# Mixture-of-experts stage: out-of-bounds row numbers for unused slots, skipped by the indirect gather and scatter

## The chip, the cores and the metric

The kernel runs on one core of one Trainium2 chip, with nothing else on the chip. The metric is the device time of one execution in microseconds (us), as the median of the runs shown. An engine is named as the profile names it: PE (matrix products), PEld (its weight loads), DVE, ACT and POOL (elementwise work), SP (which only issues transfers here). Transfers that SP issues stand in queue q1, those that POOL issues in queue q0; both are carried by the same 16 DMA engines.

## What is computed

One step of a two-layer model on 384 tokens (128 context and 256 latent ones) of width 1024. Each layer has a mixer stage (three token mixers, a merge, a layer norm), and then the stage that the change touches, a mixture of 16 experts of which every token uses two:

```python
_, idx = lax.top_k(jnp.where(in_grp, biased, -jnp.inf), TOP_K)       # 2 of 16 experts per token
w = w / jnp.sum(w, axis=-1, keepdims=True)
gates = jnp.sum(jax.nn.one_hot(idx, N_EXPERTS) * w[..., None], axis=1)
act = jax.nn.silu(einsum('nd,edf->nef', tok, w_gate)) * einsum('nd,edf->nef', tok, w_up)
out = einsum('nef,efd->nd', act * gates[..., None], w_down)
```

The expert weights are 16 x 3 matrices of 2 MB in each layer, 96 MB (MB of 1024 KB).

## The kernel before

The dense stages of a layer stream their weights through a ring of three 2 MB buffers and come before the expert stage. The change is in the expert stage, which runs once a layer and works in **turns**.

**A turn** takes two experts, 64 slots each, so that the 128 slots lie on the 128 partitions: the first expert's on 0 to 63, the second's on 64 to 127. A slot holds one token that has chosen the expert; an expert's tokens fill its slots from the lowest on. Experts are paired into eight fixed pairs. A pair with an expert of more than 64 tokens takes further turns on the same weights. The number of turns is found out at run time. With the inputs of the reference, its routing gives these used slots (first expert + second expert) for each turn:

| layer | turns 0, 1, 2, ... | used in all |
|---|---|---|
| 0 (9 turns) | 30+55, 12+63, 36+43, 42+27, 45+56, 64+64, 28+43, 43+25, 42+50 | 768 of 1152 |
| 1 (11 turns) | 14+21, 11+24, 19+34, 5+34, 64+64, 36+16, 64+64, 63+64, 0+1, 31+59, 53+27 | 768 of 1408 |

In layer 0 turns 5 and 6 are on one pair, in layer 1 turns 4 and 5, and turns 6, 7 and 8.

**Which rows move.** Per turn, PE multiplies a one-hot matrix of slots against `chosen_by` (`slots`, line 1022), which gives for each slot its token's number, gate weight and home row, and zeros for a slot that is not used. DVE copies these (`slots_in`, line 2300; `back_set`, line 2315) into `row_index` and `row_home`, one number per partition. POOL then issues two indirect transfers, each of 128 rows of 4 KB, 512 KB: the **gather** (line 1400) reads the rows `row_index` of `token_rows` in memory into `rows_in`, and the **scatter** (line 1426) writes the result `oe` to the rows `row_home` of `expert_rows`. Before the change an unused slot has token number 0, so it gathers row 0, and its home is the larger of 0 and the partition's number, so it is scattered to one of 128 rows that nobody reads.

**The order of a turn.** POOL's loop (line 1415) handles, in iteration n: wait for the down weights of this turn's pair and for the gate weights of the next turn's (`ready`, line 1405), gather for turn n+2, scatter of turn n, then `ready` for the next turn's up weights (line 1406 is the wait, behind which PE waits for the weights). The loop gathers once past the last turn: that gather is for an empty turn, and no slot of it is used. The last turn's result is not scattered but added through a matrix product (`back`, line 1085, with `hott`, line 2385). So there are 9 + 11 + 2 = 22 gathers and 8 + 10 = 18 scatters.

PE's turn is: transposes of the gathered rows (line 1032), gate and up products (line 1043), down products (line 1064). SP loads the pair's weights (line 1146) as twelve transfers of 1024 KB: two experts x (gate, up, down) x two halves, j = 0 to 5. Each has one buffer only, so a load for the next pair is issued when PE has used the buffer's content for the last time. When all scatters of the layer have landed, SP reads `expert_rows` back (line 1223, six transfers of 512 KB, queued behind the last weights), and DVE adds them up (line 2391) for the layer norm.

Of the kernel before, what the change touches and what calls it, by code (L numbers as in the profile page):

```python
# [23 lines left out]
ALU = mybir.AluOpType  # L24
# [94 lines left out]
def program(nc, a, consts, y_prompt, y_sample, new_gdn, new_gla, new_k, new_v):  # L119
# [5 lines left out]
    with ExitStack() as ctx:  # L125
# [5 lines left out]
        def sem(name):  # L131
            if name not in sems:
                sems[name] = ctx.enter_context(nc.semaphore(name))
            return sems[name]
# [97 lines left out]
        def col(at, n):  # L232
            return small[:, at:at + n]
# [140 lines left out]
        def expert_part(l, j, u):  # L374

            half = CHUNK_W // 2
            if j < RING:
                at = (dense_end[l] + j) % RING * CHUNK_W + u * half
                return ring[:, at:at + half]
            return ((xt_gla[:, 2 * half:3 * half], s_gla[:, :]), (qkvp[:, 1536:1536 + half], xt_gla[:, 0:half]),  # L380
                    (xt_gla[:, half:2 * half], proj[:, 0:half]))[j - RING][u]

        def made(eng, name, n, k=0):

# [843 lines left out]
        def _(pool):  # L1228
# [57 lines left out]
            for l in range(DEPTH):  # L1286
# [8 lines left out]
                def ln_params(which):  # L1295
                    if which:
                        pool.wait_ge(sem("x_ready"), (l * 2 + which) * T)
                    else:
                        pool.wait_ge(sem("branch_normed"), l * 3 + 3)
                    for i, name in enumerate(("ln_g", "ln_b")):  # L1300
                        pool.dma_start(lnp[:, i * D:(i + 1) * D], a[name][l, which].partition_broadcast(P)).then_inc(sem("ln_in"), 16)
# [84 lines left out]
                for name, v, dst in (("dk", dkv, new_k), ("dv", dvv, new_v)):  # L1386
                    drained(pool, (name, l, 0))
                    pool.dma_start(dst[0, l].rearrange("s h d -> s (h d)"), v[:, 0, :]).then_inc(sem("kv_out"), 16)
                ln_params(0)
                for t in range(T):  # L1390
                    drained(pool, ("htok", l, t, 1))
                    pool.dma_start(token_rows[l][t * P:(t + 1) * P, :], htok[:, t, :]).then_inc(sem("rows_out"), 16)
                pool.wait_ge(sem("rows_out"), 16 * T * (l + 1))
                before = before_layer(pool, l)

                def rows(q):

                    used(pool, "slots", q)
                    pool.sem_inc(sem("expert_rows_asked"), 1)
                    pool.indirect_dma_start(rows_in, None, token_rows[l], bass.IndirectOffsetOnAxis(row_index[:, :], 0))\  # L1400
                        .then_inc(sem("expert_rows_in"), 16)

                def ready(j, pairs):

# [10 lines left out]
                with pool.Fori(0, turns) as i:  # L1415
                    n = i + before
                    now, then = (pool.value_load(jobs[0:1, bass.ds(i + (P_AT + at), 1)], min_val=1, max_val=E // 2 + at) for at in range(2))
                    for j in (4, 5):
                        ready(j, now)
                    for j in (0, 1):  # L1420
                        ready(j, then)
                    made(pool, "gather", n + (l + 1), 1)
                    rows(n + (l + 2))
                    out_empty(pool, n + 1)
                    pool.sem_inc(sem("expert_rows_sent"), 1)
                    pool.indirect_dma_start(expert_rows[l], bass.IndirectOffsetOnAxis(row_home[:, :], 0), oe, None)\
                        .then_inc(sem("expert_rows_out"), 16)
                    for j in (2, 3):
                        ready(j, then)
                for j in (4, 5):  # L1430
# [304 lines left out]
        def _(dve):  # L1735
# [144 lines left out]
            for l in range(DEPTH):  # L1880
# [391 lines left out]
                link(dve.tensor_tensor(gates[:, :, 0:E, 0], col(sc, 48).rearrange("p (t e) -> p t e", t=T), wide(col(RS, T), E), ALU.mult))  # L2272
                dve.tensor_scalar(chosen, col(sc, 48), 0.0, None, ALU.is_gt).then_inc(sem("chosen"), 1)
                homes = gates[:, :, 0:E, 1]
                link(dve.tensor_scalar(homes, col(rk, 48).rearrange("p (t e) -> p t e", t=T), float(TOK), float(P), ALU.mult, ALU.add))
                link(dve.tensor_tensor(homes, homes, wide(c("token"), E), ALU.add))

                ps, free = full(dve, ("places", l))
# [17 lines left out]
                def slots_in(q):  # L2296

                    ps, free = made(dve, "slots", q)
                    dve.tensor_copy(slot_next, ps[:, 0:3])
                    dve.tensor_copy(row_index[:, :], ps[:, 0:1]).then_inc(free, 1)  # L2300

                def slots_kept(q, first=False):

# [5 lines left out]
                def back_set(q):  # L2309

                    dve.wait_ge(sem("slots_kept"), q + (l + 1))
                    out_empty(dve, q)
                    rows_sent(dve, l, q)
                    dve.tensor_copy(slot_used, slot_now)
                    dve.tensor_tensor(row_home[:, :], slot_now[:, 2:3], c("token")[:, 0:1], ALU.max).then_inc(sem("expert_back_set"), 1)

                def multiply(q):
                    used(dve, "gate", q)
# [2 lines left out]
                                      ps[:, :].rearrange("p (c m) -> p c m", m=4), ALU.mult).then_inc(free, 1)  # L2321

                for u in range(2):
                    ins = dve.tensor_copy(chosen_by[:, :, u, 0], c("token"))
                link(ins)
                pick(before, PAIR_EXPERTS[0], (0, 0))
                slots_in(before + l)
# [47 lines left out]
                with dve.Fori(0, turns) as i:  # L2375
# [6 lines left out]
                    slots_kept(n + 2)  # L2382
                last = turns + before
                dve.wait_ge(sem("expert_back_set"), last + 1)
                dve.tensor_scalar(hott, c("slots"), slot_used[:, 0:1], slot_used[:, 1:2], ALU.is_equal, ALU.mult)\
                    .then_inc(sem("expert_hot_set"), 1)

# [51 lines left out]
```

## Time and profile before

| | |
|---|---|
| median of 3 runs | 2093.17 us (2092.14 to 2097.1) |
| the profiled execution: its own time, its span | 2094.04 us, 2092.3 us |
| PE busy | 1860.1 us, 89% of the span |
| mean granted clock of PE | 0.958 |
| data moved | 393.17 MB (of 1000 KB), mean 188 GB/s |
| share of the 16 DMA engines' time: q1, q0 | 45.0%, 4.8% |

The span is from the first to the last instruction on the chip; 1.7 us of the execution's own time lie outside it. Busy shares are means over stages with different limits, so a stage is read from its own stretch: how much of the DMA engines' time is taken there, and what PE waited for. Times in the rows are microseconds from the start of the span. The expert stages are the stretches from about 750 to 1045 us and from about 1745 us to the end.

### The profile page before, as it was taken

Reading aid. Unit: us, or ns where it says so; the run is one execution under the profiler, and the core shown is the slowest. Engines: PE = TensorE matmul, PEld = TensorE weight load, DVE = VectorE, ACT = ScalarE, POOL = GpSimd, SP = SyncE. Lnnn points to the kernel's source line nnn. Section 1 sums busy time; section 2 is a strip of 40 time slices with the busy share of each in tenths; the row PEclk is TensorE's granted clock in tenths of the full one; section 3 lists DMA queues with packets and bytes.
Section 4 is the critical chain, followed back from the end, with each engine's and each line's share of the span. In section 5 each row is a group of like instructions: output and inputs, shape, how many; then the busy total and the mean of one; then the engine's idle time right before and its main releaser. Section 6 shows DMA issues by size and latency. Waiting matters only on the chain.

```text
span 2092.3 us, 20958 instructions
## 1 busy us (share of the span) xinstructions
PE 1860.1 (89%) x7727; PEld 997.5 (48%) x7727; DVE 871.9 (42%) x1865; ACT 426.5 (20%) x799; POOL 222.3 (11%) x237
## 2 busy tenths in 40 slices
PE   6999999999999969879599999999999996978983
PEld 3546666445444434225264666654544444424541
DVE  1527756734365540000563677574533134000006
ACT  1131143133000221111123212413400022111111
POOL 2223321000000000000001333100000000000000
PEclk8999999999999979999899999999999997999996
DMA  9530011353445569989822011126235336998393
GB/s 335 204 124 20 21 56 46 124 178 111 172 166 195 201 224 419 422 370 380 342 67 73 32 41 56 46 95 207 102 121 201 109 145 227 422 421 325 149 420 151
DMA packets 108572, 393.17 MB, mean 188 GB/s; under 512 B 6562, under 2 KB 6946, under 8 KB 83792
## 3 DMA queue, kind: packets, MB, share of 16 engines
q1 hardware_dynamic: 97456, 355.74, 45.0%
q0 software_dynamic: 11040, 36.43, 4.8%
q8 instruction: 47, 0.77, 0.2%
q14 instruction: 29, 0.24, 0.0%
HBM read 369.06 MB, written 23.08 MB: 187 GB/s over the span
## 4 chain that ended last, share of the span: by engine, by line
PE 66%; DMA 15%; DVE 10%; ACT 4%; issue 3%; SPq 1%; POOL 1%; DVEq 0%; POOLq 0%; ACTq 0%
PE bank L469 21%; DMA s_gla<-in_exp_w_up 9%; PE bank L1043 8%; PE bank L640 6%; PE bank L592 6%; PE bank L952 6%; PE bank L1064 3%; DMA ring<-in_exp_w_gate 2%; PE bank L868 2%; PE bank L656 2%; DMA qkvp<-token_rows,row_index 1%; DMA shared<-expert_rows 1%; DMA expert_rows<-shared,row_home 1%; PE bank L890 1%; PE bank L507 1%
## 5 line engine op out<-in xcount | busy, mean ns | idle before, releaser
L469 PE MATMUL bank<-ring,xt_gla 128*128 128x512 f32 x1152 | 499.8, 593 | 2.8 <-ACT xt_gla L1684 1.9
L469 PEld LDWEIGHTS bank<-ring,xt_gla 128*128 128x128 f32 x1152 | 217.4, 190 | 274.1 <-issue 271.6
L1043 PE MATMUL bank<-ring,shared 128*64 128x512 f32 x960 | 219.6, 604 | 18.4 <-POOLq L1406 17.1
L1043 PEld LDWEIGHTS bank<-ring,shared 128*64 128x64 f32 x960 | 105.1, 139 | 114.9 <-issue 42.4
L2320 DVE TENSOR_TENSOR shared<-shared,bank 128x512 f32<-128x512 f32 x20 | 21.1, 1054 | 322.7 <-PE bank L1043 322.7
L1064 PE MATMUL bank<-xt_gla,shared 128*64 128x512 f32 x320 | 141.9, 596 | 0.7 <-POOLq L1406 0.7
L640 PE MATMUL bank<-shared 128*128 128x128 f32 x1024 | 128.2, 281 | 10.1 <-DVE shared L1999 8.9
L640 PEld LDWEIGHTS bank<-shared 128*128 128x128 f32 x1024 | 121.3, 191 | 23.0 <-DVE shared L1999 15.0
L592 PE MATMUL bank<-xt_gla,ring 128*128 128x384 f32 x384 | 124.3, 486 | 2.1 <-DVE xt_gla L1780 2.1
L952 PE MATMUL bank<-ring,qkvp 128*128 128x512 f32 x288 | 125.0, 593 | 0.0
L1834 DVE SCALAR_TENSOR_TENSOR xt_gla<-ring,scol,xt_gla 128x512 f32<-128x512 f32 x168 | 112.3, 746 | 0.0
L1043 PE MATMUL bank<-xt_gla,shared 128*64 128x512 f32 x160 | 84.0, 675 | 30.2 <-POOLq L1406 30.2
L592 PEld LDWEIGHTS bank<-xt_gla,ring 128*128 128x128 f32 x384 | 72.8, 190 | 53.1 <-DVE xt_gla L1780 2.7
L1349 POOL TENSOR_TENSOR shared<-shared,cst 128x512 f32<-128x512 f32 x60 | 82.5, 1391 | 107.2 <-PE bank L640 57.3
L656 PE MATMUL bank<-ring,xt_gla 128*128 128x512 f32 x192 | 87.9, 595 | 4.5 <-ACT xt_gla L1551 3.2
L952 PEld LDWEIGHTS bank<-ring,qkvp 128*128 128x128 f32 x288 | 54.4, 190 | 68.6 <-issue 68.6
L1064 PE MATMUL bank<-qkvp,shared 128*64 128x512 f32 x160 | 72.9, 598 | 13.8 <-ACT shared L1710 13.8
L1043 PE MATMUL bank<-s_gla,shared 128*64 128x512 f32 x160 | 84.0, 675 | 0.0
L1400 POOL DMA_INDIRECT qkvp<-token_rows,row_index x22 | 21.3, 970 | 496.6 <-ACT shared L1716 197.5
L1702 ACT ACTIVATE shared<-bank 128x512 f32<-128x512 f32 x44 | 24.2, 595 | 235.7 <-PE bank L1032 235.7
L1064 PE MATMUL bank<-shared 128*64 128x512 f32 x160 | 72.0, 593 | 0.0
L1678 ACT ACTIVATE shared<-bank 128x512 f32<-128x512 f32 x30 | 17.9, 596 | 264.8 <-PE bank L469 264.8
(386 smaller groups left out, 2281.4 us busy)
## 6 DMA issues: line engine op xcount, KB each, us to landing
ring<-in_w_in SPq DMA_DIRECT2D x32, 2048.0 KB, 11.4
ring<-in_exp_w_gate SPq DMA_DIRECT2D x64, 1024.0 KB, 15.4
ring<-in_w_mod SPq DMA_DIRECT2D x24, 2048.0 KB, 8.3
ring<-in_exp_w_up SPq DMA_DIRECT2D x32, 1024.0 KB, 18.4
xt_gla<-in_exp_w_down SPq DMA_DIRECT2D x32, 1024.0 KB, 21.9
s_gla<-in_exp_w_up SPq DMA_DIRECT2D x16, 1024.0 KB, 23.2
qkvp<-in_exp_w_down SPq DMA_DIRECT2D x16, 1024.0 KB, 20.1
xt_gla<-in_exp_w_up SPq DMA_DIRECT2D x16, 1024.0 KB, 19.8
```

Source lines behind the costliest of these rows:

```text
L469: mm = pe.matmul(ps[:, 0:width], xtv[:, k, t * P:(t + 1) * P], w_of(k), start=(k == 0), stop=(k == KC - 1))
L592: mm = pe.matmul(ps[:, 0:TOK], ring_in[slot][:, k, m % 4 * P:(m % 4 + 1) * P], xtv[:, k, :], start=(k == 0), stop=(k == KC - 1))
L640: mm = pe.matmul(ps[:, h * P:(h + 1) * P], lhs(h), rhs(h), start=True, stop=True)
L656: mm = pe.matmul(ps[:, :], xtv[:, k, t * P:(t + 1) * P], ring_in[slot][:, k, :], start=(k == 0), stop=(k == KC - 1))
L868: mm = pe.matmul(ps[:, :], xtv[:, k, t * P:(t + 1) * P], ring_in[slot0[0]][:, k, :], start=(k == 0), stop=(k == KC - 1))
L952: mm = pe.matmul(ps[:, :], ot[:, s * 4 + h, t * P:(t + 1) * P], ring_dn[slot][:, h, half * W5:(half + 1) * W5], start=(h == 0), stop=(h == ...
L1043: mm = pe.matmul(ps[u * SLOTS:(u + 1) * SLOTS, :], xg[:, at:at + SLOTS], w[u][:, k, :], start=(part == k == 0), stop=(part == 1 and k == 3))
L1064: mm = pe.matmul(banks[EXPERT_BANKS["out"][half]][u * SLOTS:(u + 1) * SLOTS, :], ht[:, at:at + SLOTS], w[u][:, m, half * W5:(half + 1) * W ...
L1349: pool.tensor_tensor(gd(d, "m").rearrange("p (h i) -> p h i", h=H), gd(d, "lt").rearrange("p (h i) -> p h i", h=H), fan(c(f"level{d}_{v}" ...
L1400: pool.indirect_dma_start(rows_in, None, token_rows[l], bass.IndirectOffsetOnAxis(row_index[:, :], 0))\
L1702: act.activation(xg[:, half * W5:(half + 1) * W5], ps[:, :], ACT.Copy).then_inc(free, 1)
L1834: ins = dve.scalar_tensor_tensor(out=acc[:, cond, :], in0=w, scalar=scale, in1=acc[:, cond, :], op0=ALU.mult, op1=ALU.add)
```

## The change

Unused slots get a row number that lies outside the tables, and both indirect transfers are given a highest valid row number and told that a larger one is no error. To that end the token numbers and homes carry an offset of -4096 through the one-hot product, and 4096 is added when they are written to `row_index` and `row_home`: a used slot gets its number back, an unused one gets 4096. Since skipped rows leave `rows_in` as it was, POOL clears it once a layer. At the stage's end one more DVE instruction puts the offset right for `hott`.

```diff
--- before.py
+++ after.py
@@ -379,6 +379,8 @@
                 return ring[:, at:at + half]
             return ((xt_gla[:, 2 * half:3 * half], s_gla[:, :]), (qkvp[:, 1536:1536 + half], xt_gla[:, 0:half]),
                     (xt_gla[:, half:2 * half], proj[:, 0:half]))[j - RING][u]
+
+        NOWHERE = 4096
 
         def made(eng, name, n, k=0):
 
@@ -1387,18 +1389,21 @@
                     drained(pool, (name, l, 0))
                     pool.dma_start(dst[0, l].rearrange("s h d -> s (h d)"), v[:, 0, :]).then_inc(sem("kv_out"), 16)
                 ln_params(0)
+                full(pool, ("branch", l, 2, T - 1, 1))
+                pool.memset(rows_in, 0.0).then_inc(sem("rows_cleared"), 1)
                 for t in range(T):
                     drained(pool, ("htok", l, t, 1))
                     pool.dma_start(token_rows[l][t * P:(t + 1) * P, :], htok[:, t, :]).then_inc(sem("rows_out"), 16)
                 pool.wait_ge(sem("rows_out"), 16 * T * (l + 1))
+                pool.wait_ge(sem("rows_cleared"), l + 1)
                 before = before_layer(pool, l)
 
                 def rows(q):
 
                     used(pool, "slots", q)
                     pool.sem_inc(sem("expert_rows_asked"), 1)
-                    pool.indirect_dma_start(rows_in, None, token_rows[l], bass.IndirectOffsetOnAxis(row_index[:, :], 0))\
-                        .then_inc(sem("expert_rows_in"), 16)
+                    pool.indirect_dma_start(rows_in, None, token_rows[l], bass.IndirectOffsetOnAxis(row_index[:, :], 0),
+                                            bounds_check=TOK - 1, oob_is_err=False).then_inc(sem("expert_rows_in"), 16)
 
                 def ready(j, pairs):
 
@@ -1423,8 +1428,8 @@
                     rows(n + (l + 2))
                     out_empty(pool, n + 1)
                     pool.sem_inc(sem("expert_rows_sent"), 1)
-                    pool.indirect_dma_start(expert_rows[l], bass.IndirectOffsetOnAxis(row_home[:, :], 0), oe, None)\
-                        .then_inc(sem("expert_rows_out"), 16)
+                    pool.indirect_dma_start(expert_rows[l], bass.IndirectOffsetOnAxis(row_home[:, :], 0), oe, None,
+                                            bounds_check=P + 2 * TOK - 1, oob_is_err=False).then_inc(sem("expert_rows_out"), 16)
                     for j in (2, 3):
                         ready(j, then)
                 for j in (4, 5):
@@ -2272,7 +2277,7 @@
                 link(dve.tensor_tensor(gates[:, :, 0:E, 0], col(sc, 48).rearrange("p (t e) -> p t e", t=T), wide(col(RS, T), E), ALU.mult))
                 dve.tensor_scalar(chosen, col(sc, 48), 0.0, None, ALU.is_gt).then_inc(sem("chosen"), 1)
                 homes = gates[:, :, 0:E, 1]
-                link(dve.tensor_scalar(homes, col(rk, 48).rearrange("p (t e) -> p t e", t=T), float(TOK), float(P), ALU.mult, ALU.add))
+                link(dve.tensor_scalar(homes, col(rk, 48).rearrange("p (t e) -> p t e", t=T), float(TOK), float(P - NOWHERE), ALU.mult, ALU.add))
                 link(dve.tensor_tensor(homes, homes, wide(c("token"), E), ALU.add))
 
                 ps, free = full(dve, ("places", l))
@@ -2297,7 +2302,7 @@
 
                     ps, free = made(dve, "slots", q)
                     dve.tensor_copy(slot_next, ps[:, 0:3])
-                    dve.tensor_copy(row_index[:, :], ps[:, 0:1]).then_inc(free, 1)
+                    dve.tensor_scalar(row_index[:, :], ps[:, 0:1], float(NOWHERE), None, ALU.add).then_inc(free, 1)
 
                 def slots_kept(q, first=False):
 
@@ -2312,7 +2317,7 @@
                     out_empty(dve, q)
                     rows_sent(dve, l, q)
                     dve.tensor_copy(slot_used, slot_now)
-                    dve.tensor_tensor(row_home[:, :], slot_now[:, 2:3], c("token")[:, 0:1], ALU.max).then_inc(sem("expert_back_set"), 1)
+                    dve.tensor_scalar(row_home[:, :], slot_now[:, 2:3], float(NOWHERE), None, ALU.add).then_inc(sem("expert_back_set"), 1)
 
                 def multiply(q):
                     used(dve, "gate", q)
@@ -2321,7 +2326,7 @@
                                       ps[:, :].rearrange("p (c m) -> p c m", m=4), ALU.mult).then_inc(free, 1)
 
                 for u in range(2):
-                    ins = dve.tensor_copy(chosen_by[:, :, u, 0], c("token"))
+                    ins = dve.tensor_scalar(chosen_by[:, :, u, 0], c("token"), -float(NOWHERE), None, ALU.add)
                 link(ins)
                 pick(before, PAIR_EXPERTS[0], (0, 0))
                 slots_in(before + l)
@@ -2382,6 +2387,7 @@
                     slots_kept(n + 2)
                 last = turns + before
                 dve.wait_ge(sem("expert_back_set"), last + 1)
+                link(dve.tensor_scalar(slot_used[:, 0:1], slot_used[:, 0:1], float(NOWHERE), None, ALU.add))
                 dve.tensor_scalar(hott, c("slots"), slot_used[:, 0:1], slot_used[:, 1:2], ALU.is_equal, ALU.mult)\
                     .then_inc(sem("expert_hot_set"), 1)
```

Of the engines' rows, POOL's are given here, from the end of the mixer stage to the first two gathers of layer 0 (`qkvp` holds `rows_in`). Before:

```order
L1388 DMA new_k<-shared 128x512
L1388 DMA new_v<-shared 128x512
L1301 DMA shared<-in_ln_g 128x1024
L1301 DMA shared<-in_ln_b 128x1024
L1392 DMA token_rows<-shared 128x1024 x3
L1400 DMA qkvp<-token_rows,row_index 128x1024 x2
```

Changed:

```order
L1388 DMA new_k<-shared 128x512
L1388 DMA new_v<-shared 128x512
L1303 DMA shared<-in_ln_g 128x1024
L1303 DMA shared<-in_ln_b 128x1024
L1393 MEMSET qkvp 128x1024
L1396 DMA token_rows<-shared 128x1024 x3
L1405 DMA qkvp<-token_rows,row_index 128x1024 x2
```

The clearing stands between the layer-norm parameters and the writing of the token rows; nothing else on POOL changes its place.

## Rows read from the trace of the kernel before

**Rows 1.** The profile page: the span, and the data moved in 40 equal slices of it.

```profile
span 2092.3 us, 20958 instructions
...
GB/s 335 204 124 20 21 56 46 124 178 111 172 166 195 201 224 419 422 370 380 342 67 73 32 41 56 46 95 207 102 121 201 109 145 227 422 421 325 149 420 151
```

**Rows 2.** Busy time by stretch, layer 0's expert stage, with the columns' names.

```profile
core 0: us, PE busy (x) PEld busy (x) DVE busy (x) ACT busy (x) POOL busy (x), PEclk, DMA share, GB/s
...
851.00:883.30 32.30, 25.25 (x122) 8.72 (x120) 2.37 (x10) 3.66 (x6) 1.95 (x2) 0.95 1.01 422
...
993.90:1018.00 24.10, 18.61 (x82) 6.95 (x80) 1.81 (x6) 2.28 (x4) 3.03 (x4) 0.93 1.01 419
```

**Rows 3.** The same view, layer 1's expert stage.

```profile
1813.20:1845.50 32.30, 27.99 (x136) 12.37 (x134) 2.37 (x10) 3.65 (x6) 1.94 (x2) 0.95 1.01 422
...
1953.20:1977.00 23.80, 22.92 (x122) 12.43 (x120) 2.37 (x10) 3.65 (x6) 1.94 (x2) 1.00 0.13 44
...
2027.30:2051.50 24.20, 19.16 (x84) 7.22 (x82) 2.02 (x6) 2.28 (x4) 1.91 (x2) 0.93 1.01 418
```

**Rows 4.** DMA issues: count, size of each, median us from issue to landing.

```profile
s_gla<-in_exp_w_up SPq DMA_DIRECT2D x16, 1024.0 KB, 23.2
...
qkvp<-token_rows,row_index POOLq DMA_INDIRECT x22, 8.6
expert_rows<-shared,row_home POOLq DMA_INDIRECT x18, 11.0
```

**Rows 5.** Chain that ended last, expert stages: start, length, what.

```profile
898.59 28.17 DMA s_gla<-in_exp_w_up
...
942.23 13.80 PE bank L1043 x63
...
1006.48 11.38 DMA shared<-expert_rows
...
1860.70 28.15 DMA s_gla<-in_exp_w_up
...
2039.81 11.32 DMA shared<-expert_rows
```

**Rows 6.** POOL's timeline: start, length, line, idle before and its releaser.

```profile
738.16 0.54 POOL L1392 DMA_DIRECT2D token_rows<-shared  x1 [228.81 <-ACT shared L1693]
...
851.02 0.96 POOL L1400 DMA_INDIRECT qkvp<-token_rows,row_index  x1 [30.05 <-DMA ring<-in_exp_w_up]
...
883.35 0.96 POOL L1400 DMA_INDIRECT qkvp<-token_rows,row_index  x1 [30.07 <-DMA ring<-in_exp_w_up]
...
943.29 0.96 POOL L1400 DMA_INDIRECT qkvp<-token_rows,row_index  x1 [25.35 <-ACT shared L1716]
944.55 0.98 POOL L1426 DMA_INDIRECT expert_rows<-shared,row_home  x1 [0.30 <-issue]
...
1039.80 0.95 POOL L1292 MEMSET s_gla<- 128x1024 f32 x1 [22.77 <-PEq L1115]
```

**Rows 7.** SP's timeline: four issues of a next pair's gate weights.

```profile
767.44 4.24 SPq L1146 DMA_DIRECT2D ring<-in_exp_w_gate  x4
...
945.75 4.24 SPq L1146 DMA_DIRECT2D ring<-in_exp_w_gate  x4
...
1761.70 4.24 SPq L1146 DMA_DIRECT2D ring<-in_exp_w_gate  x4
...
1979.51 4.24 SPq L1146 DMA_DIRECT2D ring<-in_exp_w_gate  x4
```

**Rows 8.** The chain at each layer's first gather.

```profile
753.74 4.72 DMA qkvp<-token_rows,row_index
...
1749.07 4.69 DMA qkvp<-token_rows,row_index
```

**Rows 9.** DVE's timeline at the end of layer 0.

```profile
1012.10 0.48 DVE L2385 TENSOR_SCALAR shared<-cst,qkvp 128x384 f32<-128x384 f32 x1
1017.95 1.22 DVE L2391 TENSOR_TENSOR shared<-shared 128x1024 f32<-128x1024 f32 x1 [5.37 <-DMA shared<-expert_rows]
```

## The prediction

> **What bounds the kernel now.** I read the slices of the page first: in both expert stages the data rate stands near 420 GB/s, against 20 to 225 in most other slices [rows 1]. The busy times by stretch say what that means. From 851 to 883 us the DMA share is 1.01 at 422 GB/s, and PE is busy for 25 of 32.3 us [rows 2]; layer 1 has the same turn [rows 3]. Where a pair's weights serve several turns, a turn takes 23.8 us with PE at 22.9 and the DMA share at 0.13 [rows 3]. So a turn costs PE some 24 us, one that needs new weights costs the 16 DMA engines 32.3, and the engines are the limit there. The chain agrees: in those turns it runs through an up-weight load that lands 28 us after its issue [rows 5], against a median of 23.2 for all such loads [rows 4].
>
> **Where the DMA engines are full.** Four stretches, each from the issue of a next pair's gate weights [rows 7] to the last landing on which the chain waits [rows 5]. Layer 0: A, 767.4 to 926.8 (898.59 + 28.17), and B, 945.8 to 1017.9 (1006.48 + 11.38). Layer 1: C, 1761.7 to 1888.9, and D, 1979.5 to 2051.1. The ends of B and D are the reading back of the scattered rows, queued behind the last weights, with the share at 1.01 until then [rows 2, 3]; a scatter that lands sooner there wins nothing by itself, fewer bytes do.
>
> **The price of a row.** Two gathers stand 32.33 us apart (851.02 and 883.35) [rows 6]. In that turn twelve loads of 1024 KB and two row transfers of 512 KB move, 13 x 1024 KB, which at 32.33 us is 422 GB/s, the rate of the window: nothing else fills the turn. So 1024 KB cost 32.33 / 13 = 2.49 us, which is what gather and scatter together cost a turn. Their 256 rows are 16 for each engine: **0.155 us for a 4 KB row on its engine**. A share of 1.01 is a mean over 16 engines, so all of them are full, and a load has landed only when the last one has its part: what counts is the rows saved on the engine that keeps the most.
>
> **What is removed.** From the table of used slots, the unused rows that move inside the stretches: A, gathers of turns 1 to 6 and scatters of 0 to 4, 245 + 231 = 476. B, gathers of turn 8 and of the empty turn, scatters of 6 and 7: 36 + 128 + 57 + 60 = 281. C, gathers of 1 to 5, scatters of 0 to 3: 333 + 350 = 683. D, gathers of 10 and the empty turn, scatters of 8 and 9: 48 + 128 + 127 + 38 = 341. In all 1781. No row shows what a skipped row costs, nor which slots an engine carries, so I bound both. If a skipped row costs its full packet, nothing is gained. If it costs nothing, three splits are to be thought of:
> - Slots dealt out evenly: 1781 / 16 = 111 rows per engine, 111 x 0.155 = 17.3 us.
> - Runs of eight neighbouring slots: the engine with an expert's lowest eight keeps all of them unless fewer than eight are used. Saved are the empty gathers (8 + 8) and the scatter of layer 1's turn 8 (0+1 used; 7): 23 x 0.155 = 3.6 us.
> - Two runs of four, one in each half of an expert's 64 slots: with n used, the busiest engine keeps 4, and one more for each slot from the 33rd to the 36th. A keeps 80 of 88 (second expert: gathers 8+8+4+8+8+8, scatters 8+8+8+4+8), B 20 of 32, C 48 of 72 (gathers 4+6+6+8+4, scatters 4+4+6+6), D 13 of 32. Saved: 8 + 12 + 24 + 19 = 63 rows, 9.8 us.
>
> I take the third, 9.8: it lies midway between the ends that transfers really dropped can reach (3.6 and 17.3), and I keep 0 and 17.3 for the range. The Trainium skill (DMA: Bandwidth & Descriptors, "The descriptor swizzle") gives a transfer of 128 partitions just this third split, engine 0 carrying partitions 0 to 3 and 32 to 35; by it the sum would be 9.8 too, and no view here names an engine's partitions.
>
> Outside the stretches two gathers lie bare, the first of each layer (4.72 and 4.69 us), for which PE waits [rows 8]. With 43 and 93 of 128 rows unused, the gain lies between 0 and those shares of them, 1.6 + 3.4 = 5.0. Only layer 1's turn 0 (14+21) relieves the busiest engine by half, and half of 512 KB is 0.6 us at 422 GB/s; I take 1.0.
>
> **What is added,** at nothing. The clearing of `rows_in` is like a clearing of the same size that took 0.95 us [rows 6]. POOL has been idle for 228.8 us before it writes the token rows at 738 [rows 6]; the clearing waits for PE's last branch product alone, ahead of the output product, and ends inside that pause. With the cover gone it would cost 0.95 a layer. Queued behind it are those token rows, which wait for a later product anyway. The extra DVE instruction before `hott` (below 0.5 us, the length of the wider `hott` itself) falls into DVE's wait of 5.4 us for the rows read back [rows 9]. The forms of the two index writes change, not their number.
>
> **Sum.** 9.8 + 1.0 = 10.8 us off the profiled execution's 2094.04: 2083.2, which I round to **2083**. That execution is 0.9 us above the median of the runs. A measurement of this kernel tells apart about 0.3%, 6.3 us.
>
> **The rivals.**
> 1. *Even relief.* The slots are dealt out evenly, or what is full is something that all engines share, so that every byte counts. 17.3 us, and 2 for the first gathers: 2074.7. For it: the share is 1.01 and the rate 422 in every full window, as one common limit would also show. Against it: a load waits for its last part. The Trainium skill (the same page, "Where 436 GB/s comes from") has loads limited on the memory's side, at about 358 GB/s for a core, which would be such a common limit. The windows show 422, so that figure doesn't hold here.
> 2. *Little or nothing is dropped.* A skipped row keeps a packet of its own or is moved elsewhere, or the split is in runs of eight: 2090.4 to 2094.0. For it: the semaphore of each transfer must still be raised in full, so something is still issued to each engine. Against it: nothing that the trace shows.
> 3. *POOL becomes late.* The bounds test lengthens the issue of an indirect transfer by d each. POOL announces the up weights only behind gather and scatter. In a turn at PE's pace they are issued at 943.29 and 944.55 and are done at 945.53 [rows 6]; PE's gate and up products of 13.80 us begin at 942.23 [rows 5] and need the up weights halfway, at 949.1. Spare are 3.6 us, so such a turn loses 2d - 3.6. I count six of them, and the two first gathers lose d each: 14d - 21.6, which eats the gain of 10.8 from d = 2.3 on. At d = 3 it is 20.4 - 10.8 = 9.6 slower, 2103.6. For it: 128 tests are added to an issue of 0.96 us, and nothing shows their price. Against it: a test for each row would have to cost 18 ns, more than twice the 7.5 ns that the issue takes for a whole row now.
>
> **How the numbers follow.** The forecast 0.38, even relief 0.22, little or nothing 0.30, POOL late 0.10. The first two are over 6.3 us faster: 0.60. Little or nothing is within: 0.30. Slower 0.10. The range goes from 2073 (even relief, counted from the median) to 2095 (nothing gained) and leaves out POOL's case and the tails. Of the forecast alone it would be 2080 to 2087.
>
> **What would show it.** If rows are dropped, 2220 of them (gathers 512 + 768, scatters 348 + 592, outside the stretches too) take 9.1 MB from the 393.17 moved. Right, if the full turns fall below 32.3 us by 0.3 to 1 us in layer 0 and more in layer 1, the DMA share drops below 1 while PE still waits for weights, and the PE-paced turns stay at 23.9. Even relief shows the share still at 1.01 with turns near 31.2. POOL late shows longer indirect issues and PE-paced turns above 24. Wrong altogether, if the bytes fall and the turns don't: then the rows weren't what filled the engines.

## The result and the profile after

The changed kernel took 2073.23 us (median of 5 runs, 2071.74 to 2076.96); before, in the same comparison, 2092.14 (5 runs, 2086.44 to 2097.1). The ratio is 0.9909, 95% interval 0.9887 to 0.993: 18.9 us faster, where 10.8 were forecast. The profiled execution took 2076.96 us.

The page of the changed kernel, its span, data moved, and the queue of the indirect transfers (packets, MB, share of the 16 engines' span):

```profile
span 2075.2 us, 21003 instructions
...
DMA packets 108573, 384.10 MB, mean 185 GB/s; under 512 B 8782, under 2 KB 9166, under 8 KB 83792
...
q0 software_dynamic: 11040, 27.35, 3.9%
```

The same lines of the kernel before:

```profile
DMA packets 108572, 393.17 MB, mean 188 GB/s; under 512 B 6562, under 2 KB 6946, under 8 KB 83792
...
q0 software_dynamic: 11040, 36.43, 4.8%
```

The queue lost 9.08 MB and no packet. Instead, packets under 512 bytes rose by 8782 - 6562 = 2220, the number of unused rows: a skipped row is still a packet, but one of almost no length.

POOL's timeline, layer 0, the gathers. Before, the two that [rows 6] do not show:

```profile
818.70 0.96 POOL L1400 DMA_INDIRECT qkvp<-token_rows,row_index  x1 [23.78 <-issue]
...
915.68 0.96 POOL L1400 DMA_INDIRECT qkvp<-token_rows,row_index  x1 [30.08 <-DMA ring<-in_exp_w_up]
```

Changed:

```profile
814.00 1.03 POOL L1405 DMA_INDIRECT qkvp<-token_rows,row_index  x1 [23.70 <-issue]
...
845.73 1.02 POOL L1405 DMA_INDIRECT qkvp<-token_rows,row_index  x1 [29.39 <-DMA ring<-in_exp_w_up]
...
878.03 1.02 POOL L1405 DMA_INDIRECT qkvp<-token_rows,row_index  x1 [29.98 <-DMA xt_gla<-in_exp_w_up]
...
909.75 1.01 POOL L1405 DMA_INDIRECT qkvp<-token_rows,row_index  x1 [29.39 <-DMA ring<-in_exp_w_up]
```

Gather to gather, three full turns take 31.73, 32.30 and 31.72 us, against 32.3 for each before. The same view, layer 1 (before, the turn of [rows 3] at 1813 and the one behind it took 32.3 each; the second one's busy times stand first here):

```profile
1845.50:1877.80 32.30, 24.06 (x124) 8.51 (x122) 2.36 (x10) 3.65 (x6) 1.96 (x3) 1.00 1.01 422
```

```profile
1798.86 1.03 POOL L1405 DMA_INDIRECT qkvp<-token_rows,row_index  x1 [21.32 <-ACT shared L1721]
...
1829.75 1.01 POOL L1405 DMA_INDIRECT qkvp<-token_rows,row_index  x1 [28.55 <-DMA ring<-in_exp_w_up]
...
1861.78 1.03 POOL L1405 DMA_INDIRECT qkvp<-token_rows,row_index  x1 [29.71 <-DMA ring<-in_exp_w_up]
...
1937.87 1.02 POOL L1405 DMA_INDIRECT qkvp<-token_rows,row_index  x1 [21.54 <-ACT shared L1721]
...
1961.73 1.02 POOL L1405 DMA_INDIRECT qkvp<-token_rows,row_index  x1 [21.52 <-ACT shared L1721]
```

30.9 and 32.0 us here; a turn at PE's pace (1937.87 to 1961.73) still takes 23.9. Busy time by stretch, columns as in [rows 2], a full turn of layer 0 and one of layer 1:

```profile
878.00:909.70 31.70, 25.09 (x124) 9.23 (x122) 2.37 (x10) 3.66 (x6) 2.03 (x2) 0.95 1.01 422
```

```profile
1829.80:1861.80 32.00, 25.20 (x124) 9.42 (x120) 2.37 (x10) 3.65 (x6) 1.99 (x3) 0.95 1.01 421
```

Rate and share are those of [rows 2, 3]: the engines are as full as before, the turn is shorter.

Waits of PE in layer 0's expert stage (740 to 1035 us): line, releaser, us in total, times, longest. First before, then changed; the POOL line is its announcement of the up weights.

```profile
PE bank L1043 <- POOLq L1406: 27.9, 14, 3.6
PE bank L1032 <- DMA qkvp<-token_rows,row_index: 9.3, 2, 6.0
```

```profile
PE bank L1045 <- POOLq L1411: 25.4, 14, 3.5
...
PE bank L1034 <- DMA qkvp<-token_rows,row_index: 8.8, 2, 5.9
```

And in layer 1's (1735 to 2055), before and changed:

```profile
PE bank L1043 <- POOLq L1406: 19.3, 10, 3.5
PE bank L1032 <- DMA qkvp<-token_rows,row_index: 10.3, 2, 5.8
```

```profile
PE bank L1045 <- POOLq L1411: 15.3, 9, 3.5
...
PE bank L1034 <- DMA qkvp<-token_rows,row_index: 7.4, 2, 4.6
```

PE waits 6.5 us less for up weights (47.2 to 40.7) and 3.4 less for gathered rows (19.6 to 16.2). A stage's length is read from its first gather to the DVE instruction that has waited for the rows read back. For the change these are (the DVE rows stand for [rows 9]):

```profile
749.68 4.49 DMA qkvp<-token_rows,row_index
...
1738.90 3.37 DMA qkvp<-token_rows,row_index
```

```profile
1009.39 1.23 DVE L2397 TENSOR_TENSOR shared<-shared 128x1024 f32<-128x1024 f32 x1 [5.22 <-DMA shared<-expert_rows]
...
2034.13 1.23 DVE L2397 TENSOR_TENSOR shared<-shared 128x1024 f32<-128x1024 f32 x1 [5.29 <-DMA shared<-expert_rows]
```

Before, [rows 8], [rows 9] and, in layer 1:

```profile
2051.22 1.23 DVE L2391 TENSOR_TENSOR shared<-shared 128x1024 f32<-128x1024 f32 x1 [5.33 <-DMA shared<-expert_rows]
```

So the **stages** last 259.7 and 295.2 us; before, 264.2 and 302.2. That is 11.5 of the 17.1 us between the two profiled executions; the rest lies outside the two stages, where the kernels do the same but for the clearing.

### The profile page after: what moved, and what is told of

Read it like the earlier page. It is cut to its first block, busy times and chain, and to the rows that moved or that the text cites. A ratio compares the mean times of both kernels' runs of the same rounds, so it can differ in the third digit from the quotient of the medians.

```text
span 2075.2 us, 21003 instructions
## 1 busy us (share of the span) xinstructions
PE 1846.8 (89%) x7727; PEld 987.7 (48%) x7727; DVE 872.4 (42%) x1867; ACT 426.2 (21%) x799; POOL 226.4 (11%) x239
## 2 busy tenths in 40 slices
DMA packets 108573, 384.10 MB, mean 185 GB/s; under 512 B 8782, under 2 KB 9166, under 8 KB 83792
## 3 DMA queue, kind: packets, MB, share of 16 engines
q0 software_dynamic: 11040, 27.35, 3.9%
## 4 chain that ended last, share of the span: by engine, by line
PE 66%; DMA 14%; DVE 10%; ACT 4%; issue 3%; SPq 1%; POOL 1%; DVEq 0%; POOLq 0%; ACTq 0%
PE bank L471 21%; PE bank L1045 8%; DMA s_gla<-in_exp_w_up 7%; PE bank L642 6%; PE bank L594 6%; PE bank L954 6%; PE bank L1066 3%; PE bank L658 2%; DMA ring<-in_exp_w_gate 2%; PE bank L870 2%; DMA shared<-in_exp_w_down 1%; DMA qkvp<-token_rows,row_index 1%; DMA shared<-expert_rows 1%; PE bank L892 1%; PE bank L509 1%
## 5 line engine op out<-in xcount | busy, mean ns | idle before, releaser
L642 PE MATMUL bank<-shared 128*128 128x128 f32 x1024 | 128.2, 281 | 10.1 <-DVE shared L2004 8.9
L594 PE MATMUL bank<-xt_gla,ring 128*128 128x384 f32 x384 | 124.3, 486 | 2.6 <-DVE xt_gla L1785 2.6
L954 PE MATMUL bank<-ring,qkvp 128*128 128x512 f32 x288 | 125.0, 593 | 0.0
L1405 POOL DMA_INDIRECT qkvp<-token_rows,row_index x22 | 22.6, 1028 | 486.4 <-ACT shared L1721 214.5
L1707 ACT ACTIVATE shared<-bank 128x512 f32<-128x512 f32 x44 | 24.1, 595 | 224.9 <-PE bank L1034 224.9
## 6 DMA issues: line engine op xcount, KB each, us to landing
ring<-in_exp_w_up SPq DMA_DIRECT2D x32, 1024.0 KB, 17.4
xt_gla<-in_exp_w_down SPq DMA_DIRECT2D x32, 1024.0 KB, 19.8
```

The source lines that it names most:

```text
L594: mm = pe.matmul(ps[:, 0:TOK], ring_in[slot][:, k, m % 4 * P:(m % 4 + 1) * P], xtv[:, k, :], start=(k == 0), stop=(k == KC - 1))
L642: mm = pe.matmul(ps[:, h * P:(h + 1) * P], lhs(h), rhs(h), start=True, stop=True)
L954: mm = pe.matmul(ps[:, :], ot[:, s * 4 + h, t * P:(t + 1) * P], ring_dn[slot][:, h, half * W5:(half + 1) * W5], start=(h == 0), stop=(h == ...
L1707: act.activation(xg[:, half * W5:(half + 1) * W5], ps[:, :], ACT.Copy).then_inc(free, 1)
```

## The experiments

Theories, as the expectations use them: B, the prediction's (a dropped row counts on the engine that keeps the most, with the slots split in two runs of four); E, its rival even relief; and, from e9 on, P, that the mis-sized term is the start of the stages, where PE waits for the first two gathers. Stage lengths below are read as above from each profile; g0, g1, ... are a layer's gathers.

| kernel | us | before, same chip | ratio, 95% | stages L0 + L1, us |
|---|---|---|---|---|
| changed, first comparison | 2073.23 | 2092.14 | 0.9909 [0.9887, 0.993] | 259.7 + 295.2 |
| changed again (e1) | 2079.58 | 2091.86 | 0.9939 [0.9918, 0.996] | 258.5 + 291.5 |
| tests only (e2) | 2092.93 | 2091.86 | 1.0002 [0.9987, 1.0018] | 264.5 + 304.9 |
| gather only (e3) | 2078.41 | 2091.86 | 0.9943 [0.9922, 0.9965] | 261.9 + 295.9 |
| scatter only (e4) | 2085.2 | 2091.86 | 0.9975 [0.9953, 0.9996] | 262.3 + 300.6 |
| dealt out (e5) | 2074.0 | 2095.7 | 0.9902 [0.9872, 0.9932] | 257.0 + 293.8 |
| packed (e6) | 2081.86 | 2095.7 | 0.9941 [0.9919, 0.9962] | 262.6 + 299.6 |
| changed (e7) | 2075.41 | 2095.7 | 0.99 [0.9873, 0.9928] | 258.8 + 291.6 |
| no rows (e8) | 2036.02, one run | 2095.7 | | 240.0 + (277.1) |
| first two gathers (e9) | 2089.18 | 2094.64 | 0.9982 [0.9964, 1.0] | 261.9 + 298.7 |
| all but those (e10) | 2076.5 | 2094.64 | 0.9913 [0.9896, 0.993] | 261.9 + 293.7 |
| changed (e11) | 2076.6 | 2094.64 | 0.9902 [0.9882, 0.9922] | 259.3 + 293.0 |

**e1: the changed kernel again.** No edit.

> The changed kernel again, for the size of the gain. Theory B (the DMA engine that keeps the most rows sets the full stretches): 63 rows of 0.155 us and 1 us at the first gathers, about 11 us under before; more than that has to be found outside the four full stretches. Theory E (even relief, every byte counts): 17 to 19 us under before, all of it inside the expert stages.

It was 12.3 us faster on this chip. With e7 and e11, four comparisons give 18.9, 12.3, 20.3 and 18.0, mean 17.4: a single comparison of this kernel is good to some 4 us, so this one, near B's 11, doesn't tell B from E.

**e2: the tests and the clearing alone.** The bounds tests, the memset and the extra DVE instruction stay, but every unused slot gets the row it had before.

```diff
-    dve.tensor_scalar(row_index[:, :], ps[:, 0:1], float(NOWHERE), None, ALU.add).then_inc(free, 1)
+    dve.tensor_copy(row_index[:, :], ps[:, 0:1]).then_inc(free, 1)
...
-    dve.tensor_scalar(row_home[:, :], slot_now[:, 2:3], float(NOWHERE), None, ALU.add).then_inc(...)
+    dve.tensor_tensor(row_home[:, :], slot_now[:, 2:3], c("token")[:, 0:1], ALU.max).then_inc(...)
```

> Everything that the change adds (bounds tests, clearing of the gathered rows, one DVE instruction) with all row numbers in bounds, so that every row still moves. Both theories: no gain, 393.17 MB moved, full turns of 32.3 us, indirect issues about 0.05 us longer, time within 0.3% of before. If the time falls by several us here, part of the gain doesn't come from the dropped rows at all.

No change of time, 393.18 MB moved. So the added work costs nothing that shows (the interval is some 3 us wide to either side), and the gain comes from rows that aren't moved. The stages, 3 us longer than before's without a cause in the kernel, show how far one profile's stage length can be trusted.

**e3 and e4: one side alone.** e3 skips rows in the gather only, e4 in the scatter only; the other side's bounds test goes too (in e4 the clearing as well), and its row numbers are those of before. e3's edit:

```diff
-    pool.indirect_dma_start(expert_rows[l], bass.IndirectOffsetOnAxis(row_home[:, :], 0), oe, None,
-                            bounds_check=P + 2 * TOK - 1, oob_is_err=False).then_inc(...)
+    pool.indirect_dma_start(expert_rows[l], bass.IndirectOffsetOnAxis(row_home[:, :], 0), oe, None).then_inc(...)
```

> Unused rows are dropped from the gathers alone (1280 of 2220 rows). Theory B: the busiest engine is relieved of 4 + 8 + 12 + 8 = 32 rows in the four full stretches, 5.0 us, and 1 us at the first gathers: 6 us under before. Theory E: 918 rows inside the stretches over 16 engines, 8.9 us and 2: 11 us.

> Unused rows are dropped from the scatters alone (940 of 2220 rows). Theory B: 4 + 4 + 12 + 7 = 27 rows on the busiest engine, 4.2 us under before. Theory E: 863 rows over 16 engines, 8.4 us.

Both win, 13.5 and 6.7 us, and in the stages 10 and 5 (from 567.9, the mean of before and e2): there, together what the whole change gives. In size they decide nothing: 13.5 is above B's 6 and E's 11, 6.7 between B's 4.2 and E's 8.4, and together they are 20.2 where the change won 12.3 on the same chip. The three full turns of layer 0, from POOL's timelines, tell more: e3 has 31.7, 32.3, 32.3; e4 has 32.3, 32.3, 31.8; the change 31.7, 32.3, 31.7. By the split in two runs of four, the only rows dropped on the busiest engine there are the gather's in the first (turn 3) and the scatter's in the third (turn 3 again): four rows each, 0.62 us. Each appears where its side is skipped, and only there. The busiest engine is meant over the whole stretch, not turn by turn: here it has the lowest slots of the second expert. In the third full turn the engine with the first expert's lowest slots moves all its 16 rows, and yet the turn gets shorter.

**e5 and e6: the same rows dropped, on other engines.** The slot of an expert's n-th token is permuted. In e5 used slots go round the eight engines of the expert, in e6 they fill both runs of one engine before the next. Both drop the same 9.1 MB as the change. The two orders, of which each kernel has one, and the place that uses them:

```diff
+    s = np.arange(TOK) % SLOTS
+    rank = (s // 4 % 8) + 8 * (s % 4 + 4 * (s // 32))      # e5
+    rank = 8 * (s // 4 % 8) + (s % 4 + 4 * (s // 32))      # e6
...
-    ins = dve.tensor_tensor(hot[:, :, u, :], fan(c("slots")[:, bass.ds(firsts[u], SLOTS)], T),
+    ins = dve.tensor_tensor(hot[:, :, u, :], fan(c("ranks")[:, bass.ds(firsts[u], SLOTS)], T),
```

> As the change, but an expert's tokens fill its 64 slots so that, if an engine carries two runs of four slots, the used ones are dealt out one by one over the eight engines of the expert. Theory B (busiest engine, two runs of four): 84 rows are saved on the busiest engine instead of 63, 13.0 us instead of 9.8, so about 3 us faster than the change on the same chip and both expert stages about 3 us shorter together. Theory E (even relief already): the same as the change within 1.5 us in the stages. Another split of slots over engines would be relieved less than the change has it or equally.

> As the change, but an expert's tokens fill the eight slots of one engine first, then those of the next, so that a busiest engine keeps all its rows in almost every turn. The bytes dropped are the same 9.1 MB. Theory B: only 23 rows are saved on the busiest engine, 3.6 us instead of 9.8, so about 6 us slower than the change on the same chip, and 9 us slower than the dealt-out kernel. Theory E: no difference from either.

> The changed kernel once more, for comparison with the two orders of slots on the same chip. Both theories: 10 to 18 us under before; theory B puts it 3 us above the dealt-out kernel and 6 us under the packed one, theory E level with both.

POOL's timeline of e6, the gathers of the same three turns:

```profile
809.80 1.03 POOL L1408 DMA_INDIRECT qkvp<-token_rows,row_index  x1 [23.39 <-issue]
...
842.05 1.01 POOL L1408 DMA_INDIRECT qkvp<-token_rows,row_index  x1 [29.92 <-DMA ring<-in_exp_w_up]
...
874.38 1.02 POOL L1408 DMA_INDIRECT qkvp<-token_rows,row_index  x1 [30.01 <-DMA ring<-in_exp_w_up]
...
906.71 1.01 POOL L1408 DMA_INDIRECT qkvp<-token_rows,row_index  x1 [30.01 <-DMA ring<-in_exp_w_up]
```

32.25, 32.33 and 32.33: with as many bytes gone as in the change, the full turns are as long as before. Its page has the same loss of bytes:

```profile
DMA packets 108573, 384.26 MB, mean 185 GB/s; under 512 B 8782, under 2 KB 9166, under 8 KB 83792
...
q0 software_dynamic: 11040, 27.35, 3.9%
```

In e5 the middle turn shortens too:

```profile
813.33 1.03 POOL L1408 DMA_INDIRECT qkvp<-token_rows,row_index  x1 [22.70 <-issue]
...
845.02 1.01 POOL L1408 DMA_INDIRECT qkvp<-token_rows,row_index  x1 [29.36 <-DMA ring<-in_exp_w_up]
...
876.88 1.02 POOL L1408 DMA_INDIRECT qkvp<-token_rows,row_index  x1 [29.53 <-DMA ring<-in_exp_w_up]
...
908.62 1.01 POOL L1408 DMA_INDIRECT qkvp<-token_rows,row_index  x1 [29.42 <-DMA ring<-in_exp_w_up]
```

31.69, 31.86 and 31.74: 0.63, 0.47 and 0.59 us less than before, where the busiest engine now drops 4, 3 and 4 rows, 0.62, 0.47 and 0.62 us. This refutes even relief as the mechanism: bytes alone don't shorten a full turn.

The semaphores show it engine by engine. The loads of one half matrix for a pair's two experts count on one semaphore, one load 2.49 us behind the other, so the trace has 32 landings for the two, two for each of the 16 engines (without the engine's name). Paired, they give one time for each engine. The next to last down load of layer 0's sixth pair lands on them 160.2 to 162.2 us after g1 before, 152.0 to 160.4 in the change, and 148.2 to 161.6 in e6, where most engines run far ahead and the last is nearly as late as before.

In total time, e6 keeps 13.8 of the 20.3 us that the change wins on that chip, but in the stages only 5.7 of 16. The rest lies outside them: its profiled execution came to its first gather at 745.5 us, before's at 753.7, on the same work. Why its runs gain that much there isn't shown (their mean granted clock is 0.961 against 0.955 before, as it is in e7); the case against even relief rests on the turns. e5 is level with the change in time (2074.0 and 2075.41) and in the stages (550.8 and 550.5), as E expected; B's 3 us did not appear. In layer 0 the load above lands at 159.0, 1.4 sooner than in the change (by 9 rows: 1.3). In layer 1 this lead was lost in the first turn: g1 to g2 took 24.1 us at a granted clock of 0.79 with 398 GB/s, in e7 19.5 at 1.00 with 418. That is one profile; whether it is chance isn't shown.

**e8: no row at all.** All row numbers are out of bounds, so no expert row is moved and the experts' contribution is left out; only layer 0's stage can be compared, since layer 1 routes by other data.

```diff
-    link(dve.tensor_scalar(homes, ..., float(TOK), float(P - NOWHERE), ALU.mult, ALU.add))
+    link(dve.tensor_scalar(homes, ..., float(TOK), float(P), ALU.mult, ALU.add))
...
-    ins = dve.tensor_scalar(chosen_by[:, :, u, 0], c("token"), -float(NOWHERE), None, ALU.add)
+    ins = dve.tensor_copy(chosen_by[:, :, u, 0], c("token"))
```

> The price of a row by itself: every row number lies out of bounds, so no row is gathered or scattered at all (the expert stage works on zeros, and its sums are left out of the output). The routing of layer 1 then differs, so only layer 0's stage counts. Both theories: 120 rows leave each engine in the two full stretches of layer 0, 120 x 0.155 = 18.6 us, and up to 2 us at the first gather, so the stage from first gather to first sum falls from 264.2 to about 244 us, unless PE's pace of 23.9 us a turn begins to hold it.

Layer 0's stage fell by 24.2 us, to 240.0, 4 us lower than expected. Two of its full turns, busy time by stretch:

```profile
835.10:865.10 30.00, 24.07 (x124) 8.32 (x122) 2.36 (x10) 3.65 (x6) 2.02 (x2) 1.00 1.02 420
865.10:895.10 30.00, 24.06 (x124) 8.31 (x122) 2.36 (x10) 3.66 (x6) 2.04 (x3) 1.00 1.02 420
```

2.3 us less than 32.3 for 16 rows on each engine: 0.144 us saved by a skipped row, near the 0.155 of the prediction. The difference may be the cost of its empty packet.

**e9 and e10: the first two gathers of each layer, and all the rest.** e9 drops rows only there, e10 everywhere else.

```diff
-    def slots_in(q):
+    def slots_in(q, top):
...
-    dve.tensor_scalar(row_index[:, :], ps[:, 0:1], float(NOWHERE), None, ALU.add).then_inc(free, 1)
+    dve.tensor_scalar(row_index[:, :], ps[:, 0:1], float(NOWHERE), float(top), ALU.add, ALU.min).then_inc(free, 1)
```

> Unused rows are dropped from the first two gathers of each layer alone (43 + 53 and 93 + 93 rows, an eighth of the 2220); the other gathers read row 383 for an unused slot, and all scatters are as before. Theory P (the mis-sized term is the start of the stages: PE waits for these two gathers, and what it loses there holds up the down loads of the second pair): 3 to 5 us under before, nearly all of it in layer 1, where the first gather's landing falls from 4.7 to about 3.4 us. Theory B as forecast (1.0 us at the first gathers and 4 rows, 0.6 us): 1.6 us under before, not to be told from it.

> The complement: dropped from all scatters and from all gathers but each layer's first two. Theory P: about 10 us under before and 4 us above the change on the same chip; the first gather lands after 4.7 us again in layer 1, the full turns keep their 31.7, 32.3, 31.7 us in layer 0. Theory B as forecast: within 2 us of the change.

> The changed kernel on the same chip, to compare the two parts with. Both theories: 13 to 18 us under before, as the earlier runs of it showed (12.3 and 20.3).

e9: the chain at layer 1's first two gathers (start, length):

```profile
1747.42 3.36 DMA qkvp<-token_rows,row_index
...
1763.60 8.59 DMA qkvp<-token_rows,row_index
```

e10, where these two gathers move all rows:

```profile
1733.91 4.75 DMA qkvp<-token_rows,row_index
...
1751.36 10.00 DMA qkvp<-token_rows,row_index
```

1.4 us each. e9 won 5.5 us by the medians (interval of the ratio 0 to 7.5) and its stages are 7.3 shorter, about what P had. But e10 is level with the change (2076.5 and 2076.6), where P wanted it 4 us above; its stages are 12.2 shorter and the change's 16. P isn't borne out. That the two parts don't add up is taken up below.

## Why the prediction was right in kind and short in size

The measured 2073.2 lies at the very low end of the range, which is the time of even relief, and under the 2080 to 2087 given for the forecast alone. The mechanism held in the full turns:

- **The engines are the limit, and the busiest one counts.** Shown by the full turns. In four of them the split in two runs of four drops 4, 0, 4 rows (layer 0: 0.62, 0, 0.62 us) and 2 (layer 1: 0.31). Measured 0.6, 0, 0.6 and 0.3, in all four profiles of the change. (The first of the four also took 32.0 in e2 and 31.9 in e9, which drop nothing there, so it counts for less; the others kept to 32.3 where nothing was dropped.) e6 and e5 show that the place of the rows counts. The Trainium skill's split (DMA: Bandwidth & Descriptors, "The descriptor swizzle") is this one; the four turns agree with it.
- **The price of a row** (0.155 us) holds to a tenth (e8).
- **Nothing added costs anything** (e2). The indirect issue grew from 970 to 1028 ns, and the turns at PE's pace stayed at 23.9, so POOL late is out. Little or nothing dropped is out by the packets.
- **Even relief** gave 2074.7, the nearest number, by a mechanism that e6 refutes: that is luck.
- **Many reads of one row** are another rival: before, every unused slot gathers row 0. The five full turns before gather 59, 27, 0, 89 and 0 such rows and took 32.3 us each, so these reads weren't slow by themselves.

The size fails in particular pieces. Each is a difference on POOL's timelines; "before" is the mean of before and e2, "changed" of the four profiles of the change (after, e1, e7, e11):

| piece | forecast | before | changed | gain |
|---|---|---|---|---|
| g0 to g1, both layers | 1.0 | 36.3 | 34.8 | 1.6 |
| A, L0 g1 to g3 | 0 | 46.7 | 46.0 | 0.7 |
| A, L0 three full turns, g3 to g6 | 1.2 | 96.8 | 95.7 | 1.1 |
| A, L0 g6 to g7 | 0 | 28.1 | 26.5 | 1.6 |
| B, L0 g7 to the sum | 1.9 | 74.4 | 72.5 | 1.9 |
| C, L1 g1 to g4 | 2.5 | 79.7 | 74.3 | 5.4 |
| C, L1 full turn, g4 to g5 | 0.3 | 32.3 | 32.0 | 0.3 |
| C, L1 g5 to g6 | 0.9 | 27.5 | 26.6 | 0.9 |
| L1 at PE's pace, g6 to g10 | 0 | 95.5 | 95.5 | 0 |
| D, L1 g10 to the sum | 3.0 | 50.5 | 48.1 | 2.4 |
| sum | 10.8 | | | 15.9 |

The **step that failed** is a term of the sum, the rows of stretches A and C: 8 and 24 rows, 1.2 and 3.7 us by "what counts is the rows saved on the engine that keeps the most", measured 3.4 and 6.6. The excess of 5.2 us sits in A's two pieces with a forecast of 0 and in C's first. The rule has it that all engines run level before the change, because "all of them are full". They are full (share 1.01 from g1 to g4 of layer 1, before and after), but they aren't level, and the engine that was last isn't the one that keeps the most rows. The term "I take 1.0" for the bare gathers was short as well, 1.6 against it, inside its own bounds of 0 to 5.0; all of it is in layer 1, where the first gather lands 1.3 us sooner (4.69 to 3.37). B, D and the single full turns came out as forecast to within 0.6. These 15.9 us are close to the 17.4 of the four comparisons; the forecast's 10.8 is not.

**What brings the excess in C.** The times of the 16 engines for the next to last load of C, in us after g1, in order, paired as under e6; "by rows" is 127.9 less 0.144 for each row that the split drops on an engine:

| kernel | the 16 engines |
|---|---|
| before | 127.9 127.9 128.0 128.0 128.0 128.0 128.0 128.1 128.2 128.2 128.3 128.6 128.7 129.0 129.5 130.0 |
| changed | 119.0 119.9 120.5 120.5 120.6 121.2 121.2 121.6 122.2 122.5 122.7 123.1 123.1 123.2 123.6 124.3 |
| changed, by rows | 119.3 119.3 119.3 120.1 120.7 121.0 121.0 121.9 122.3 122.4 122.7 123.3 123.3 123.3 123.9 124.4 |
| packed (e6) | 118.5 118.5 119.0 119.0 119.2 119.6 119.6 119.9 120.2 120.6 123.3 124.2 126.3 126.7 127.7 127.8 |
| packed, by rows | 118.7 118.7 118.7 118.7 118.7 118.7 119.3 119.8 119.8 120.7 123.3 123.9 126.3 127.0 127.9 127.9 |

Before, every engine moves the same rows, and still the last one lands 2.1 us behind the first (2.8 in e2). In the change the last one is at 124.3 (124.2 in the other three profiles): that is the front of before, 127.9, less the 24 rows of the engine that keeps the most, 3.5 us. So that engine had been in front, the late ones have dropped enough rows to overtake it, and the load lands 5.8 us sooner, some 3.5 for the rows and 2.1 for the lag. e6 shows the lag by itself: two of its engines drop no row in C, and they end at the front of before; the load lands 2.2 us sooner, where the rule gives nothing. At the end of A the same reading gives 162.2 before, 160.4 in the change (1.2 for 8 rows, 0.6 of lag) and 161.6 in e6. Which engines are late before, and why, the trace doesn't say.

This is also why e9 and e10 don't add up. In e9 each engine drops 4 or 8 rows in C, the fullest 4 (0.6 us); the load lands at 128.6, 1.4 us sooner, as if the late ones had dropped 8 (1.2). In e10 the fullest drops 20: 127.9 less 2.9 is 125.0, and 125.0 is measured, 5.0 us sooner. Both gain of the lag, and there is only one lag to gain.

**What brings the excess at the end of A.** The turn g6 to g7, before and changed, with the columns as before:

```profile
915.70:943.30 27.60, 21.88 (x109) 7.97 (x107) 2.36 (x10) 3.66 (x6) 1.95 (x3) 0.94 0.71 296
```

```profile
909.75:936.30 26.55, 20.50 (x109) 7.54 (x107) 2.37 (x10) 3.66 (x6) 2.02 (x3) 1.00 0.62 258
```

The DMA engines are no longer full there, and PE is busy 1.4 us less for the same work at a granted clock of 1.00 instead of 0.94. Before, TensorE was granted the lower of its levels, 1.2 of 2.4 GHz, from 926.8 to 930.2 us, right after PE had waited 3.5 us. In the change the same wait (917.4 to 920.9) is followed by no such stretch; the last one came at 888.4 to 891.8, in a full turn, where PE waits for loads anyway. All four profiles of the change have 20.5 us at 1.00 here, e2 has 22.9 at 0.88, and e3 to e6, e9 and e10 have 0.94. So this 1.6 goes with TensorE's clock; whether the change brings it or chance did isn't settled. Lag and clock together make 0.6 + 2.1 + 1.6 = 4.3 of the 5.2 us; the rest is less than the 1.7 us by which before and e2 differ in C's first piece. There, the clock isn't the cause: e1 had 0.85 from g1 to g2 and needed 22.8 us for it, the other three 1.00 and 19.5 to 19.8, and all four took 74.3 from g1 to g4.

**A sign that was wrong:** "the DMA share drops below 1 while PE still waits". It stayed at 1.01 to 1.02, in e8 too. Idle engines would have lowered it; the relieved ones had the next load's packets waiting and went on.

Of the differences between runs, a part comes from outside the stages. The stretch between the two expert stages, which no kernel here alters but for the clearing at its end, took 734.6 us at a granted clock of 0.96 in e1 and 727.3 at 0.98 in e10 (busy time by stretch, columns as before):

```profile
1012.70:1747.30 734.60, 673.24 (x2580) 377.54 (x2576) 379.57 (x768) 173.75 (x335) 79.83 (x76) 0.96 0.31 108
```

```profile
1006.60:1733.90 727.30, 666.18 (x2580) 372.98 (x2576) 379.75 (x768) 173.55 (x336) 79.87 (x76) 0.98 0.32 110
```

In both, TensorE went between its levels of 2.4 and 1.2 GHz, and was at the lower for 52 and 34 us. The instructions are the same; differences of 5 us between two runs say nothing of the expert stage.

## What to carry to other kernels

Where several engines share each transfer, price a saving by the part that lands last, not by the bytes: the same 9.1 MB shortened full turns by 0.6 us or by nothing, according to which engine they were taken from. A sum by rows on the fullest engine is good for single turns in the middle of a full stretch. Over a whole stretch, ask first which part lands last while all have equal work: here a lag of 2.1 us before made a gain of 5.8 us out of 3.5. Check such a sum on the length of single full turns, which agree to 0.1 us between the four profiles of the change where whole runs spread by 4. An unused row with an out-of-bounds number is cheap to skip, and its test hides behind POOL's idle time.

## What the runs showed that was not expected

- A skipped row keeps its packet: 11040 packets on the queue with and without the change, 2220 more under 512 bytes.
- An empty gather beside weight loads lands hardly sooner than a full one: 7.4 us after its issue at 986.64 us, 8.7 for the full one issued at 878.03. Where nothing else runs, dropping 93 of 128 rows took the landing from 4.69 [rows 8] to 3.37. That beside a full queue the landing is mostly the packets of the other queue in between is argued from this, not shown.
- A DMA share of 1.01 to 1.02 doesn't show that all engines are equally late: it stood there before with parts of one load landing 2.0 us apart at the end of A, and 8.4 in the change (152.0 to 160.4).
